# A two-layer decoder step on eight cores: load order, bank rings, token order from pooling on, and the samples' states

### What does this kernel compute?

```python
def even_layer(x, c, g, aw, ab, w_in, cw, cb, w_out, ...):
    shift, scale, gate = adaln(c, aw, ab)              # silu(c) @ aw + ab
    h = rmsnorm(x, g) * (1 + scale) + shift
    bg, cg, xv, ga, q, k, v, gb = split(h @ w_in)
    y_a = bg * conv3(cg * xv) * silu(ga)
    y_b = dilated_attention(q, k, v) * silu(gb)        # (128,1), (512,4), (2048,16)
    return x + gate * (concat(y_a, y_b) @ w_out)

def odd_layer(x, ...):
    u, gc, q, k, v, gd = split(h @ w_in)
    y_c = pool_mix(u) * silu(gc)                       # mean of the last 2, 4, 8, 16 rows minus the row
    state = decay * state + k^T v                      # retention, a sample's state is 256x256 per head
    o = rms_normalised(q @ state)
    y_d = o * silu(gd)
    return x + gate * (concat(y_c, y_d) @ w_out)
```

### What does the change do?

Start of `l`: the first adaLN piece is issued ahead of the parameter rows, the four pieces have four buffers, and GpSimd issues the weights of the projections piece by piece behind them. The norm of the first tiles is moved ahead by one group.

```diff
     f.awp = [A.alloc("awp", [8, 512], F32) for _ in range(2)]
+    f.awp += [hT[:, :, OWN + b * 1024:OWN + (b + 1) * 1024].bitcast(F32) for b in range(2)]
...
-        load3(0)
...
         for ti in range(18):
+            if ti == 1:
+                e.wait_ge(*f.ap.at(0))
+                load3(0)
+            if ti == 3:
+                e.wait_ge(*f.ap.at(1))
+                loadg(0)
...
-        for k in [x for x in cst if x != "dbias"]:
+        ld_w(0)
+        e.dma_start(out=PB2[24:56, :], in_=I["cs"].rearrange("v (j p) -> (v j) p", p=128)).then_inc(*cin.up(None, 16))
```

```diff
+    HELD = ["cg1", "xv1", "bg1", "cg2", "xv2", "bg2", "bg3"]
+    EVEN = [u for u in (" ".join(x for x in y.split() if x not in HELD) for y in FULL) if u]
+    ODD = ["-" + u for u in HELD] + LAST
...
-        slots = FULL if h < NH - 1 else LAST
+        slots = FULL if h < NH - 2 else EVEN if h < NH - 1 else ODD
...
-            if h == NH - 1:
-                e.wait_ge(*l.pe.at(("bg", NH - 2, 3)))
-                for k in range(16):
-                    e.dma_start(out=o0.wo[k], in_=wov0[:, k, :]).then_inc(*o0.w_in.up(None, 16))
+                if h == NH - 1 and 10 <= s < 18:
```

```diff
+        restart([6, 7, 0, 1, 2, 3, 4, 5])
+        e.wait_ge(*o0.w_in.at())
+        for ti in range(3):
+            o0_tile(e, ti)
         stage_end(e, l.pe.at(), l.pv.at(), l.t_pe.at(), l.z_pe.at())
...
-        for ti in range(NTI):
+        for ti in range(3, NTI):
             t2, sub = divmod(ti, 2)
+            o0_tile(e, ti)
+            if sub and t2 > 1:
                 turned(t2 - 1)
+            if ti == 4:
+                turned(0)
```

```diff
-                    pl = c.pld[hf][u % 2].rearrange("p (n r i) -> p n i r", r=16, i=8)
-                    for n4 in range(4):
-                        cs = slice(16 + n4 * 128, 144 + n4 * 128)
-                        i = e.scalar_tensor_tensor(out=pl[:, n4], in0=view(fin[:, cs], [8, 16]), scalar=1.0 / w_, in1=view(ue[:, cs], [8, 16]),
-                                                   op0=ALU.mult, op1=ALU.subtract)
+                    pl = c.pld[hf][u % 2]
+                    i = e.scalar_tensor_tensor(out=pl, in0=fin[:, 16:528], scalar=1.0 / w_, in1=ue[:, 16:528], op0=ALU.mult, op1=ALU.subtract)
...
+                    if gp and tt >= 2 and s == (3 if tt == 2 else 1):
+                        c_tail_pe(e, gp - 1, tt - 1)
...
-                i = e.transpose(pb[:, j * 128:(j + 1) * 128], d.y[x % 2][:, j * 128:(j + 1) * 128], ident_b)
+                i = e.matmul(p[:, j * 128:(j + 1) * 128], lhsT=d.y[x % 2][:, j * 128:(j + 1) * 128], rhs=d.perm, start=True, stop=True)
```

```diff
-                        e.matmul(p[:, 0:256], lhsT=d.ksel[0:NS, s, kc * 128:(kc + 1) * 128], rhs=zs1[0:NS, 512:768], start=True, stop=True).then_inc(*d.t_pe.up(("ts", hd, s, kc)))
...
-                        e.scalar_tensor_tensor(out=Sd[s][kc], in0=Sd[s][kc], scalar=float(GDEC[hd]), in1=bk(("d", "ts", hd, s, kc))[:, 0:256],
+                        e.scalar_tensor_tensor(out=Sd[s][kc], in0=d.vb[:, s, :], scalar=d.kcol[:, kc, s:s + 1], in1=Sd[s][kc],
                                                op0=ALU.mult, op1=ALU.add).then_inc(*d.t_dve.up(("Sd", hd, s, kc)))
...
+    def values(e, hd):
+        e.dma_start(out=VS[hd], in_=zs1[:, 512:768]).then_inc(*d.vs_out.up(hd, 16))
...
+        e.dma_start(out=d.vb.rearrange("p s v -> p (s v)"), in_=VS[hd].rearrange("s v -> (s v)").partition_broadcast(128)).then_inc(*d.vb_in.up(hd, 16))
...
+            if 1 <= ti <= 4:
+                tail(3, ti)
```

More of the change, by code:

```diff
@@ L736, in l_pe, with o0_tile @@
                 z(h // 2, "q")
+        restart([6, 7, 0, 1, 2, 3, 4, 5])
+        e.wait_ge(*o0.w_in.at())
+        for ti in range(3):
+            o0_tile(e, ti)
         stage_end(e, l.pe.at(), l.pv.at(), l.t_pe.at(), l.z_pe.at())
+    def o0_tile(e, ti):
+        t2, sub = divmod(ti, 2)
+        if sub == 0:
+            e.wait_ge(*o0.y_in[t2 % 2].at(t2))
+        for half in range(2):
+            p = take(e, ("o0", ti, half), o0.dve.at((ti, half)))
+            for k in range(16):
+                i = e.matmul(p[:, :], lhsT=o0.yt[t2 % 2][:, k, sub * 128:(sub + 1) * 128], rhs=o0.wo[k][:, half * 512:(half + 1) * 512], start=k == 0, stop=k == 15)
+            i.then_inc(*o0.pe.up((ti, half)))
     def l_act(e):
         def gate(h, kind, c):
-            dst, s = (l.sga, l.sga_d) if kind == "ga" else (l.gbs, l.gbs_d)
+            dst, s = (l.sga_of[h], l.sga_d) if kind == "ga" else (l.gbs, l.gbs_d)
             if h and c == 0:
-                e.wait_ge(*(l.ya.at((h - 1, 3)) if kind == "ga" else l.yb_d.at(4 * h - 1)))
+                if kind == "gb":
+                    e.wait_ge(*l.yb_d.at(4 * h - 1))
+                elif h == NH - 1:
+                    e.wait_ge(*l.sc_pe.at(jbase(h) - 1))
+                else:
+                    e.wait_ge(*l.ya.at((h - 1, 3)))
             e.wait_ge(*l.pe.at((kind, h, c)))
@@ L858, in l_act @@
         e.activation(out=scT, in_=PT2[:, 24:64].rearrange("p (v k) -> p k v", k=8), func=AF.Silu).then_inc(*ada_sc.up())
-        for ti in range(4):
+        for ti in range(8):
             square(ti)
+        group(0)
         for g in range(4):
-            group(g)
             for c in range(2):
-                if g < 3 or c == 0:
-                    square(4 * g + 4 + 2 * c)
-                    square(4 * g + 5 + 2 * c)
+                if g < 2 or (g == 2 and c == 0):
+                    square(4 * g + 8 + 2 * c)
+                    square(4 * g + 9 + 2 * c)
                 unit(-1, "K%d" % (2 * g + c))
             unit(-1, "q%d" % g)
+            if g < 3:
+                group(g + 1)
             gate(0, "ga", g)
@@ L1086, in l_dve @@
         e.wait_ge(*f.col.at())
+        group(0)
         for g in range(4):
-            group(g)
-            for ti in range(4 * g + 4, min(4 * g + 8, 17)):
+            for ti in range(4 * g + 8, min(4 * g + 12, 17)):
                 xn(ti)
             unit(-1, "T%d" % g)
+            if g < 3:
+                group(g + 1)
             if g == 0:
@@ L1107, in l_dve @@
             for s in range(n + 1):
+                if h % 2 and TAIL.get(s) == "den":
+                    tail(h // 2, "den")
                 if s < n:
@@ L1222, in l_pool @@
         for ti in range(18):
+            if ti == 1:
[4 more added lines that the diff above has]
+                loadg(0)
+            if ti == 6:
+                e.wait_ge(*f.ap.at(2))
+                for t, k in ((l.T1, "T1"), (l.T2, "T2"), (l.T3, "T3")):
+                    e.dma_start(out=t, in_=C[k]).then_inc(*l.tab_in.up(None, 16))
+            if ti == 8:
+                e.wait_ge(*f.ap.at(3))
+                load3(1)
             rstd(ti, f.sq.at(ti), ti)
-            if ti == 8:
+            if ti == 12:
                 rstd(NTI, f.sd.at("sum"), "s", 4)
@@ L1249, in l_pool @@
                     loadg(h // 2 + 1)
+                if h == NH - 1 and 10 <= s < 18:
+                    if s == 10:
+                        e.wait_ge(*l.pe.at(("bg", NH - 2, 3)))
+                    for w in (2 * s - 20, 2 * s - 19):
+                        e.dma_start(out=o0.wo[w], in_=wov0[:, w, :]).then_inc(*o0.w_in.up(None, 16))
                 if s >= k + 1 and (s - 1) % k == 0:
@@ L1424, in l_sp @@
                     tail(h // 2, TAIL[s])
+                if h == NH - 1 and s == 2:
+                    e.wait_ge(*mods_out.at(23))
+                    for a, t in ((0, shT), (1, gsc)):
+                        e.dma_start(out=t[:, 1, :], in_=MODS[1, a, NS].rearrange("(j p) -> p j", p=128), allow_slow_non_contiguous=True).then_inc(*later_in.up("columns", 16))
+                if h == NH - 1 and s == 11:
+                    e.wait_ge(*l.z_pe.at((h // 2, "q")))
+                    e.wait_ge(*l.vp.at(h))
+                    e.wait_ge(*l.pv.at(jbase(h) - 1))
+                    for b in range(2):
+                        e.wait_ge(*l.ya_out[b].at((h - 1, 2 + b)))
+                        e.wait_ge(*l.yb_out[b].at(4 * h - 2 + b))
+                    for t2 in range(2):
+                        e.dma_start(out=o0.yt[t2], in_=Ysc[t2]).then_inc(*o0.y_in[t2].up(t2, 16))
+                    e.wait_ge(*mods_out.at(7))
+                    e.dma_start(out=o0.gate, in_=MODS[0, 2, NS].partition_broadcast(128)).then_inc(*o0.par_in.up("gate", 16))
+                    for b in range(2):
+                        e.wait_ge(*l.kvo_out[b].at((h, 6 + b)))
+                    e.dma_start(out=o0.n.xbuf[0], in_=xrow[0, 0]).then_inc(*o0.n.x_in[0].up(0, 16))
                 if (h, s - 1) in PIECES:
@@ L1474, in emit @@
     o0.n.L, o0.n.tag = 1, "o0"
+    o0.g4 = A.alloc("gate4", [D], F32, parts=4)
+    o0.n.msh = A.alloc("msh1", [2, D], F32, parts=4)
+    assert A.off <= m_off
+    A.off = m_off
+    o0.yt = [A.alloc("yt", [16, 256], BF16) for _ in range(2)]
+    o0.gate = A.alloc("gate_rep", [D], F32)
+    o0.sqj = A.alloc("sq_junk", [D], BF16)
+    o0.ss = A.alloc("ss32", [NTI], F32)
```

(105 more changed lines are left out.)

247 lines of the change are left out of this document (115 added, 132 removed).

### What does the profiler show before the change?

The page is one execution under the profiler, slowest core; times in us unless marked ns, Lnnn a source line. Parts: engine busy times, 40 slices in busy tenths (PEclk is TensorE's granted clock), DMA queues, the critical chain, the costliest instruction groups (busy, mean ns, idle before and its releaser), DMA issues.

```text
span 2862.1 us, 58346 instructions; the slowest of 8 cores (2831.7 to 2862.1 us)
## 1 busy us (share of the span) xinstructions
PE 2505.0 (88%) x20298; PEld 1328.0 (46%) x20298; DVE 1225.1 (43%) x2282; ACT 1195.1 (42%) x2237; POOL 781.3 (27%) x872
## 2 busy tenths in 40 slices
PE   3767999999999999999999748887986779999898
PEld 0434555555555555555555423333542335555443
DVE  0345544555445544474544612222237652322223
ACT  0455455454554544545455313433121225545312
POOL 1123323333333322333224222223013211222123
PEclk9879999999999999999999979999997889999889
DMA  9353344243452433334424483444203111321434
GB/s 205 103 117 100 44 91 78 60 103 44 90 77 59 104 44 77 83 61 80 74 64 103 55 180 104 138 163 101 21 1 46 17 19 29 64 49 38 106 105 129
DMA packets 357225, 230.97 MB, mean 81 GB/s; under 512 B 190482, under 2 KB 329882, under 8 KB 354887
## 3 DMA queue, kind: packets, MB, share of 16 engines
q1 hardware_dynamic: 242656, 184.56, 22.6%
q0 software_dynamic: 114288, 42.67, 15.4%
HBM read 205.63 MB, written 64.46 MB: 94 GB/s over the span
## 4 chain that ended last, share of the span: by engine, by line
PE 69%; DVE 11%; issue 7%; ACT 5%; DMA 3%; POOL 2%; SPq 2%; DVEq 0%; another core or an unknown queue 0%; ACTq 0%; POOLq 0%
PE pair L512 19%; PE pair L1540 8%; PE pair L526 5%; PE pair L2516 4%; PE pair L1763 4%; PE pair L2160 4%; DVE pair L957 3%; PE pair L623 3%; PE pair L597 3%; PE pair L1892 2%; DVE pld L2002 2%; PE pair L2167 2%; PE pair L2153 2%; PE pair L560 2%; ACT pT L813 1%
## 5 line engine op out<-in xcount | busy, mean ns | idle before, releaser
L957 DVE SCALAR_TENSOR_TENSOR pair<-T,pair 128x512 f32<-128x512 bf16 x704 | 453.1, 691 | 391.4 <-PE pair L597 381.1
L813 ACT ACTIVATE pT<-pair 128x1024 bf16<-128x1024 f32 x352 | 360.6, 1025 | 540.6 <-DVE pair L957 536.6
L512 PE MATMUL pair<-hT,w 128*128 128x512 bf16 x2048 | 494.7, 386 | 45.1 <-ACT U L801 21.1
L512 PEld LDWEIGHTS pair<-hT,w 128*128 128x128 bf16 x2048 | 184.7, 99 | 260.7 <-issue 70.4
L1540 PE MATMUL pair<-hT,yt 128*128 128x512 bf16 x1024 | 236.6, 393 | 58.4 <-DMA yt<-Ysc 28.6
L526 PE MATMUL pair<-w,hT 128*128 128x256 bf16 x2048 | 254.7, 280 | 15.8 <-ACT hT L759 11.3
L512 PE MATMUL pair<-hT,wg 128*128 128x512 bf16 x1024 | 230.2, 382 | 0.0
L526 PEld LDWEIGHTS pair<-w,hT 128*128 128x128 bf16 x2048 | 196.5, 100 | 54.6 <-issue 21.6
L1540 PEld LDWEIGHTS pair<-hT,yt 128*128 128x128 bf16 x1024 | 101.1, 100 | 189.2 <-issue 78.4
L623 PE MATMUL pair<-pT,V 128*64 128x64 bf16 (+3 forms) x3328 | 144.4, 216 | 26.7 <-ACT pT L813 22.3
L512 PEld LDWEIGHTS pair<-hT,wg 128*128 128x128 bf16 x1024 | 97.9, 99 | 123.4 <-issue 13.7
(11 more groups left out here) (297 smaller groups left out, 3771.6 us busy)
## 6 DMA issues: line engine op xcount, KB each, us to landing
V<-VN SPq DMA_DIRECT2D x32, 512.0 KB, 6.1
yt<-Ysc SPq DMA_DIRECT2D x16, 1024.0 KB, 5.0
xbuf<-xp SPq DMA_DIRECT2D x32, 512.0 KB, 4.4
w<-w_in_e POOLq DMA_DIRECT2D x48, 256.0 KB, 8.4
V<-xp SPq DMA_DIRECT2D x24, 512.0 KB, 5.4
awq<-ada_w_o SPq DMA_DIRECT2D x24, 512.0 KB, 5.2
awp<-ada_w_e SPq DMA_DIRECT2D x4, 2048.0 KB, 12.5
VN<-V SPq DMA_DIRECT2D x16, 512.0 KB, 3.0
```

The lines of the kernel that those rows point to most:

```text
L512: i = e.matmul(p[:, :], lhsT=W[:, k, c0:c0 + 128], rhs=hT[:, k, t0:t0 + 512], start=k == 0, stop=k == 7)
L813: e.activation(out=l.pT[J % 3].rearrange("p h n -> p (h n)"), in_=pair[J % 2][:, :], func=AF.Exp).then_inc(*l.exp.up(J))
L957: i = e.scalar_tensor_tensor(out=v, in0=t, scalar=float(SLOPES[2 * g + hh] * DIL[kind[1]]), in1=v, op0=ALU.mult, op1=ALU.add)
```

### How fast was the old version?

| what | value |
|---|---|
| time, median of 3 (lowest, highest) | 2891.91 us (2883.72, 3028.77) |
| the profiled execution's own time | 2863.61 us |
| its span (slowest core, core 7) | 2862.1 us |
| busy: PE, DVE, ACT, POOL | 2505.0, 1225.1, 1195.1, 781.3 us (88, 43, 42, 27%) |
| granted TensorE clock, mean of core 7 | 0.95 |
| last matmul of stage `l`, first of `o0` | about 1649, 1690.4 us |
| PE busy and clock in 1650 to 1700 us | 18.4 us, 0.67 |
| PE busy and clock in 2700 to 2750 us | 39.0 us, 0.76 |
| chain of stage `l`'s last head | holds a transfer Kc<-ck of 19.0 us |
| first matmul of the last projection (line 2516) | 2733.5 us |

### What happened to the run time?

New time over old: 0.919, so faster.

The changed kernel takes 2660.02 us (median of 3, 2656.44 to 2971.18) against 2891.91 us: a ratio of 0.919, with a 95% interval of 0.9118 to 0.9261, so 214 to 255 us saved. Forecast were 2722 us, range 2665 to 2785. The 2971.18 us are an execution in which every core was granted a lower clock (0.81 to 0.93), and executions of this kind are left out of the ratios. The profiled execution of the changed kernel took 2656.44 us and its slowest core (core 0) has a span of 2654.9 us.

A forecast was written before the change was run, and what follows sets the result against it. TensorE, busiest engine in all stages (88% of the span), was to lose its waits: terms sum to 179 us, cut to 170 us for overlap and clock, so from 2892 to 2722 us, range 2665 to 2785 us.

The forecast's parts named there:

- the deduction: Whole kernel: a little taken off the 179 us, to 170 us, as terms overlap and the clock may fall elsewhere.
- The start: Start of the kernel: four buffers, and pieces ahead of the projection weights, end the adaLN pieces' matmuls some 20 us earlier.
- The last two heads: End of attention: the last head gets seven units of work from the head before and fills holes, about 12 us.
- Between attention and the output stage: TensorE does nothing for about 39 us; three tiles and their loads ahead of the barrier cover 37 us.
- The output stage: TensorE on two banks waits 15.8, 13.8 and 10.4 us; eight banks and an earlier sample path save about 40 us.
- Pooling: Pooling stage: with the pooled tile as one instruction some 50 us go, and TensorE alone bounds the stage.
- both large waits: Pooling: TensorE's waits on s_y (31.1 us) and the one ppo buffer (24.0 us) stand behind VectorE writing pieces of 128.
- The end: Samples' outer products and the tail ahead of the last projection go: about 20 us, less permuting matmuls and GpSimd fades.

### Why was the prediction wrong?

The prediction summed the stretches in which TensorE stood still, stage by stage, came to 179 us, took 9 us off, and gave 2722 us; measured were 2660.02 us, 5 us under its range. The main cause of the 232 us is the one it named: TensorE stands still less, at the start, in the output stage, in pooling and ahead of the last projection. The largest part is the output stage, where eight banks instead of two, put alone into the kernel before, shortened the stretch from attention to the `s` stage from 344.4 to 281 us. What failed is a term left at nothing, a gap read too long, several sizes, and the deduction. Of the 62 us that were missed, by the stretches of the two profiles, 32 are the missing term, 11 pooling, 10 the end, 1 the start and 9 the deduction; attention and the output stage together take back 29, and 28 lie in no stretch, 25 of them between the timed and the profiled kernel before.

- **The term that was missing: the norm's order.** The forecast priced only the earlier end of the adaLN matmuls at the start. It had nothing for the norm being done one group ahead of the projections. With that order alone put back, the stretch from the first projection to the first attention score took 76.8 us instead of 50.1 us and the next one 125.5 us instead of 113.6 us; against the kernel before (68.3 and 127.7 us), the two stretches gained 32 us. This is the largest single error, and over half of the 62 us.
- **The start: 20 us forecast, 20.9 us measured, but not by the four buffers.** The adaLN matmuls ended at 57.7 us instead of 80.0 us (medians of the cores). All of that was won before the first of them, which started at 17.7 us instead of 44.3 us as its piece was issued ahead of the parameter rows and the wait for these was shorter too (15.1 us on core 0, before 31.1 us on core 7); from there to the last one it took 40.0 us, before 35.7 us. No run put the buffers back alone.
- **The last two heads: 12 us forecast, none shown.** Moving seven units of work into the last head was to fill its holes. The last two intervals, from one samples' gate projection to the next and on to the last projection matmul, took 180.6 + 86.7 = 267.3 us before and 171.2 + 101.7 = 272.9 us after; in five more kernels with this attention they took 270.7 to 274.7 us, in one with the old attention 272.7 us. One shrank about as much as the other grew. What held it (the units or the output weights' loads beside them) wasn't tried alone. In the six intervals ahead of them the forecast had no term, but the change lets VectorE make the samples' denominators earlier in their step there, and TensorE's wait for them fell from 10.3 to 2.2 us. The six took 1088.2 us before and 1095.7 us in the changed kernel's profile, but 1076.7 to 1081.3 us in the five other kernels with the new attention and 1086.1 us in the one with the old. So the 11.8 us that attention lost in the changed kernel's profile did not come again.
- **Between attention and the output stage: 37 us forecast for tiles and loads ahead of the barrier, out of 39 us of doing nothing.** The 39 us were a misreading: on core 7 TensorE waited 28.6 us, ran matmuls of the output stage from 1675.95 us on, and waited 5.6 us more ahead of 1690.36 us, which the forecast took for the first of them. From the last projection matmul of attention to the first output matmul it was 25.7 us before and 8.8 us in the changed kernel (medians). The three tiles have little part in it: with none ahead it was 13.2 us, and the whole stretch was 5 us shorter than with three (267.9 against 272.8 us), as the other engines waited at the barrier for just these tiles (VectorE for 21.6 us) and TensorE then waited for inputs issued only behind it (6.0 us on core 7).
- **The output stage: 40 us forecast for eight banks and an earlier path of the samples, 63 us measured** when the kernel before got the eight banks and nothing else. The forecast summed three waits for evictions to 40 us and left a fourth of 5.6 us out; all four went. TensorE's busy time on core 7 fell by another 15.3 us, of which about 9 us are the clock, 1.00 instead of 0.96 in the steady part (an estimate from these two and 234.3 us of busy time). The two terms together, 77 us forecast and 71.6 us measured, came out near each other by luck: one was far too large and the other far too small.
- **Pooling: 50 us forecast, 61.2 us measured.** TensorE stood still for 72.3 us of this stage before and for 21.7 us after (core 7), 50.6 us less, as forecast. The missing 11 us are its busy time, down from 158.8 to 146.3 us at equal work, with a granted clock of 0.83 before and 0.95 after. The Trainium skill, on the page TensorE: Matmul & The Clock Gate (What's actually happening), says that "the default state is throttled, and activity releases the throttle"; these rows agree. The pieces on VectorE were the main cause, as said: with the four pieces alone put back the stage took 215.1 us instead of about 168, VectorE being busy for 155.8 us of it instead of 101.4 us. But the forecast put both large waits down to them, and one was not: with the pooled tile in one instruction and the samples' small work where it stood before, TensorE still waited some 20 of the 31.1 us on the samples' s_y, and the stage took 185.8 us.
- **The end: 20 us forecast, 30.4 us measured.** The samples' last tail, moved between the tiles of the last projection, is worth 19 us by itself and the rest 11 us, with the outer products that kept TensorE busy for 20.9 us gone from the stage.
- **The 9 us taken off for overlap and clock.** In pooling, the one stage where two parts were put back one by one, the pieces (47.5 us) and the places of the small work (18.2 us) add up to the whole gain of 64 us. A deduction for a lower clock had the wrong sign: the mean granted clock rose from 0.950 to 0.976 on core 7.
- **What no stretch holds.** The kernel before ran 20 to 28 us longer when it was timed than when it was profiled, and the forecast was set against the timed median. The pair of profiles is uneven: on a third chip, where the kernel before took 2866.32 us, the changed kernel without tiles ahead took 2633.76 us, and its stretches, set against those of the kernel before in the table, add up to 231 us. There, nothing is left over, and attention is 4 us shorter, not 12 us longer.

### What carries over to other kernels?

Where a ring of buffers is cut down for one stage, see who inherits it: one line that gave the output stage eight banks instead of two shortened the way from attention to the next stage by 63 us, more than any other line tried here. Where TensorE idled in pieces, in the output stage and in pooling, the idle time in the profile was less than the gain, as its matmuls also ran at a higher clock once the gaps closed. Before a gap is priced, read on the engine's own timeline where it ends: the chain of the profile showed the output stage's matmuls only from 14 us after TensorE had begun with them. And work pulled ahead of a barrier is no gain if the others wait at that barrier for it; the loads can go ahead without it.

### What was not expected of the hardware?

A VectorE instruction that wrote 128 columns in permuted order kept the engine for 39.4 / 64 = 0.62 us, and one that wrote 512 in order for 10.5 / 16 = 0.66 us: four times the columns at nearly the same price. The Trainium skill, on the page VectorE: DVE Perf Modes (The TRN2 errata), says that instructions with a source in SBUF pay a fixed extra cost each and that tiles should have 512 elements or more. Instructions on 128 columns in order, which stand in the trace of the kernel before (busy us, mean ns), show such a cost, but a much smaller one:

```profile
L2387 DVE TENSOR_TENSOR ATb<-pair,c_causal 128x128 bf16<-128x128 f32 x64 | 18.0, 281 | 10.8 <-PE pair L2191 10.8
L1002 DVE TENSOR_TENSOR s_b<-s_a,cw 4x128 f32<-4x128 f32 x8 | 2.4, 297 | 0.0
```

They took 0.28 to 0.30 us, where 512 columns in order took 0.69 us. So the count alone does not make 0.62 us: about half of it, 0.3 us, goes with the permuted write. They are other operations (two inputs, no scalar), so this is an estimate.

Turning y by a matmul with a permutation matrix into fp32 took TensorE as long as the transpose did: 17.6 us busy for 128 of them against 17.7 us, so the permutation came free on TensorE.
